# Two transformer stacks on one core: the feed-forward loop with a one-cell silu first and the even tile's low half moved, and rotary keys in two versions with zeros on one half of the rows

### Which function is being tuned?

```python
def swiglu(h, w_gate, w_up, w_down):                    # first stack, twice a layer, F = 2816
    return (jax.nn.silu(h @ w_gate) * (h @ w_up)) @ w_down

# second stack, once a layer
h = rmsnorm(x, ffn_norm[l])
u = h @ ffn_w_up[l]
a, bv = u[..., :D_FF], u[..., D_FF:]
a = causal_dwconv_2(a, ffn_conv_w[l], ffn_conv_b[l])    # three taps over the positions
x = x + (jax.nn.silu(a) * bv) @ ffn_w_down[l]

# second stack, latent attention: 4 heads, blocks of 128 queries
s = (jnp.einsum('bqhd,bkhd->bhqk', qn_b, k_nope)        # 128 features
     + jnp.einsum('bqhd,bkd->bhqk', qr_b, k_rope)).astype(jnp.float32) * scale   # 64 rotary features,
s = jnp.where(mask[None, None], s, jnp.finfo(jnp.float32).min)                   # one key for all heads
p = jax.nn.softmax(s, axis=-1).astype(v.dtype)
```

### What does the change do?

Three edits.
- In the feed-forward loop ScalarE starts every iteration with a silu of one cell, ahead of any wait.
- In the same loop VectorE writes the even tile's low half after it has scaled the odd tile's gate, and not before; the odd tile's low half stays last.
- In the latent attention ScalarE makes a second pair of rotary keys (high and low) with rows 0 to 63 multiplied by 0, in the place of the cosine and sine tables, and then multiplies rows 64 to 127 of the first pair by 0. The scores' rotary matmuls take all 128 rows, with the first pair for even heads and the second for odd ones.

```diff
+    odd_at = top[0]
     mcos = place("mcos", [S])
     msin = place("msin", [S])
+    kr_odd_hi = place("kr_odd_hi", [S], F32R, at=odd_at)
+    kr_odd_lo = place("kr_odd_lo", [S], F32R, at=odd_at + S * 4)
...
-    krrope, qrrope = sig("krrope", 5), sig("qrrope", 8)
+    krrope, qrrope = sig("krrope", 9), sig("qrrope", 8)
...
     def ffn_act(act, f, l, gain, ready, conv, behind=0):
         plain_act(act, f.norm, l, gain, ready, behind)
         with act.Fori(0, KF // 2) as i:
+            act.activation(st[:, 0, 46:47], one[:, 0:1], ACT.Silu)
             for s in range(2):
...
                 v.tensor_tensor(gs[:, s, :], bank[s][:, :], rstd_rows[:, :], ALU.mult).then_inc(f.gate.sem, 1)
+                if s == 1:
+                    v.wait_ge(f.act_hi.sem, f.act_hi(l, tile))
+                    v.tensor_tensor(al[:, bass.ds(i * 2, 1), :], af[:, 0, :], f32(ah[:, bass.ds(i * 2, 1), :]),
+                                    ALU.subtract).then_inc(f.act_lo.sem, 1)
...
-                v.wait_ge(f.act_hi.sem, f.act_hi(l, tile + 1))
-                v.tensor_tensor(al[:, bass.ds(tile, 1), :], af[:, s, :], f32(ah[:, bass.ds(tile, 1), :]),
-                                ALU.subtract).then_inc(f.act_lo.sem, 1)
+                if s == 1:
+                    v.wait_ge(f.act_hi.sem, f.act_hi(l, tile + 1))
+                    v.tensor_tensor(al[:, bass.ds(tile, 1), :], af[:, 1, :], f32(ah[:, bass.ds(tile, 1), :]),
+                                    ALU.subtract).then_inc(f.act_lo.sem, 1)
...
-        pe.wait_ge(krrope.sem, krrope(l, 5))
+        pe.wait_ge(krrope.sem, krrope(l, 9))
 
         def scores(h, t, out):
-            r, q = head_rows(h), slice(t * P, (t + 1) * P)
-            n = (t + 1) * P
+            q, n = slice(t * P, (t + 1) * P), (t + 1) * P
+            k_hi, k_lo = (kr_hi, kr_lo) if h % 2 == 0 else (kr_odd_hi, kr_odd_lo)
             mm3(pe, out[:, 0:n], qn_hi[:, h, q], qn_lo[:, h, q], kn_hi[:, h, 0:n], kn_lo[:, h, 0:n], True, False)
-            return mm3(pe, out[:, 0:n], qr_hi[r, h // 2, q], qr_lo[r, h // 2, q], kr_hi[r, 0:n], kr_lo[r, 0:n],
+            return mm3(pe, out[:, 0:n], qr_hi[:, h // 2, q], qr_lo[:, h // 2, q], k_hi[:, 0:n], k_lo[:, 0:n],
                        False, True)
...
+        def rotary_key_halves():
+            act.wait_ge(krrope.sem, krrope(l, 5))
+            act.wait_ge(qrrope.sem, qrrope(l, 6))
+            for odd, both in ((kr_odd_hi, kr_hi), (kr_odd_lo, kr_lo)):
+                act.activation(odd[:, :], f32(both[:, :]), ACT.Copy, scale=halfcol[:, 1:2]).then_inc(krrope.sem, 1)
+            act.wait_ge(krrope.sem, krrope(l, 7))
+            for both in (kr_hi, kr_lo):
+                act.activation(both[:, :], f32(both[:, :]), ACT.Copy, scale=halfcol[:, 0:1]).then_inc(krrope.sem, 1)
...
-        for i in range(4):
+        for i in range(2):
+            u_high(i)
+        rotary_key_halves()
+        for i in range(2, 4):
             u_high(i)
```

### What did one profiled run look like?

One profiled execution on the slowest core, in us unless ns is written; L12 is line 12 of the kernel. 1 busy time (PEld: TensorE's weight loads), 2 busy tenths in 40 slices (PEclk: granted clock), 3 DMA queues, 4 the chain that ended last, 5 costly groups with the idle time before them and its releaser, 6 DMA issues.

```text
span 3702.9 us, 44229 instructions
## 1 busy us (share of the span) xinstructions
PE 3548.4 (96%) x16768; PEld 2893.1 (78%) x16768; DVE 2023.2 (55%) x2958; ACT 1008.3 (27%) x1670; POOL 1930.3 (52%) x1177
## 2 busy tenths in 40 slices
PE   7999998989999999999898999989999999999998
PEld 6888776878888888876687888867778787777887
DVE  5553697636542454269653554057576525766641
ACT  2120246232110111024623211035433203533310
POOL 5666451436666666644143666631266663236664
PEclk9999999999999999999899999999999999999999
DMA  3323381312233223337031223344122235412232
GB/s 133 97 94 94 96 193 35 127 56 92 97 97 98 97 97 93 100 104 180 29 131 49 94 97 99 95 124 121 40 97 97 88 100 145 114 49 89 97 97 85
DMA packets 106684, 362.43 MB, mean 98 GB/s; under 512 B 14304, under 2 KB 14720, under 8 KB 105856
## 3 DMA queue, kind: packets, MB, share of 16 engines
q1 hardware_dynamic: 91648, 319.41, 26.9%
q0 software_dynamic: 8640, 31.46, 4.6%
q10 hardware_dynamic: 6208, 8.92, 0.9%
HBM read 317.27 MB, written 2.10 MB: 86 GB/s over the span
## 4 chain that ended last, share of the span: by engine, by line
PE 71%; DVE 12%; issue 6%; ACT 6%; DMA 3%; POOL 2%; ACTq 1%; DVEq 0%; SPq 0%; POOLq 0%
PE banks L553 23%; PE banks L554 23%; PE banks L555 23%; DVE diagonals L920 2%; DMA w_raw<-mid 1%; DVE h_lo L902 1%; DVE square_sum L677 1%; ACT probs L983 1%; DVE squares L924 1%; ACTq L647 1%; DMA w_lo<-w_raw 1%; DVE w_lo L594 1%; ACTq L646 1%; ACT diagonals L889 1%; ACT probs L977 1%
## 5 line engine op out<-in xcount | busy, mean ns | idle before, releaser
L589 POOL CAST w_hi<-w_raw 128x1024 fp32r<-128x1024 f32 (+1 forms) x540 | 563.6, 1044 | 1404.0 <-PE banks L555 1297.1
L594 POOL TENSOR_TENSOR w_lo<-w_raw,w_hi 128x1024 fp32r<-128x1024 f32 (+1 forms) x508 | 1235.8, 2433 | 40.6
L553 PE MATMUL banks<-h_hi,w_hi 128*128 128x512 f32 x2928 | 1161.4, 397 | 49.9 <-DVE h_lo L902 21.3
L554 PE MATMUL banks<-h_lo,w_hi 128*128 128x512 f32 x2928 | 1147.7, 392 | 0.0
L555 PE MATMUL banks<-h_hi,w_lo 128*128 128x512 f32 x2928 | 1146.9, 392 | 0.0
L553 PEld LDWEIGHTS banks<-h_hi,w_hi 128*128 128x128 f32 x2928 | 554.4, 189 | 185.9 <-issue 44.7
L555 PEld LDWEIGHTS banks<-h_hi,w_lo 128*128 128x128 f32 x2928 | 554.2, 189 | 117.9
L554 PEld LDWEIGHTS banks<-h_lo,w_hi 128*128 128x128 f32 x2928 | 554.9, 190 | 111.8
L553 PE MATMUL banks<-act_hi,w_hi 128*128 128x512 f32 x1056 | 411.9, 390 | 5.2 <-DVE act_lo L930 4.2
L555 PE MATMUL banks<-act_hi,w_lo 128*128 128x512 f32 x1056 | 411.5, 390 | 0.0
L554 PE MATMUL banks<-act_lo,w_hi 128*128 128x512 f32 x1056 | 411.3, 390 | 0.0
(11 more groups left out here) (391 smaller groups left out, 4335.6 us busy)
## 6 DMA issues: line engine op xcount, KB each, us to landing
w_raw<-gu SPq DMA_DIRECT2D x176, 512.0 KB, 3.5
w_raw<-mid SPq DMA_DIRECT2D x120, 512.0 KB, 3.5
w_raw<-up SPq DMA_DIRECT2D x88, 512.0 KB, 3.5
w_raw<-dn SPq DMA_DIRECT2D x96, 448.0 KB, 3.3
w_raw<-mix SPq DMA_DIRECT2D x62, 512.0 KB, 3.5
w_lo<-w_raw POOLq DMA_DIRECT2D x50, 512.0 KB, 5.1
w_raw<-dn SPq DMA_DIRECT2D x48, 512.0 KB, 3.5
w_raw_third<-mid SPq DMA_DIRECT2D x10, 512.0 KB, 5.0
```

The costliest lines, as they stand in the source:

```text
L553: pe.matmul(out, w_hi, m_hi, start=start, stop=False, skip_group_check=True)
L554: pe.matmul(out, w_hi, m_lo, start=False, stop=False, skip_group_check=True)
L589: g.tensor_copy(wh[:, ch.slot, 0:width], raw_tile(ch, width)).then_inc(Ring.hi[ch.slot], 1)
L594: eng.tensor_tensor(wl[:, ch.slot, 0:width], raw_tile(ch, width), f32(wh[:, ch.slot, 0:width]), ALU.subtract).then_inc(Ring.split[ch.slot], 1)
```

### How long did it take before?

| | |
|---|---|
| time, median of 3 runs | 3700.86 us (3700.54 to 3710.74) |
| profiled execution, its own time | 3704.7 us |
| span of its trace | 3702.9 us |
| TensorE matmul (PE) busy | 3548.4 us, 96% |
| VectorE (DVE) busy | 2023.2 us, 55% |
| GpSimd (POOL) busy | 1930.3 us, 52% |
| ScalarE (ACT) busy | 1008.3 us, 27% |
| mean granted TensorE clock | 0.979 |

### What was expected?

The prediction took TensorE, busy for 96% of the span, to bound the kernel in both places; 10.5 us from the attention plus 6.5 us from the feed-forward made 17 us, so 3684 us, range 3675 to 3693.

### Faster or slower?

Run time stayed within half a per cent, down by 0.44%.

The changed kernel takes 3687.47 us (median of 8 runs, 3684.74 to 3694.22); the kernel before, in the same comparison, 3705.28 us (3700.54 to 3713.58). The ratio is 0.9956, 95% interval 0.9943 to 0.997, so it is faster by 0.44%, about 16 us, with 11 to 21 us in the interval. The ratio is not the quotient of the two medians, which is 0.9952. The profiled execution has a span of 3685.9 us.

What follows compares the result with a forecast made beforehand.

Steps and rivals of the forecast that it cites:

- The feed-forward term: Second stack's feed-forward loops: a shorter VectorE chain saves 4.2 us and 1.3 of each 2.6 us, about 6.5 us.
- the single 4.2 us wait: First of the second stack's convolution loops: VectorE lags, TensorE pays 4.2 us at the last low half; this should go.
- The table load: Convolution feed-forward loop: a 1.28 us ScalarE load stands in every iteration's chain; the first silu moves it before the gate wait.
- The first stack's loops: First stack's feed-forward loops: TensorE has no such waits there, so nothing is gained.
- The attention term: Latent attention: 128 rows throughout save about 0.37 us for each of 32 score tiles, 12 us, counted as 10 to 11.
- The key copies: Before the attention: four added ScalarE copies, about 0.6 us each, fit into 7.9 us of ScalarE idle time, costing nothing.

### Why was the prediction right in the sum and wrong in its terms?

The prediction was 3684 us, 17 us less than the 3701 us measured then, in the range 3675 to 3693. The kernel took 3687.47 us, about 16 us (11 to 21) less than the kernel before in the same comparison, whose median there was 3705.28 us. The sum held by luck: one term was too small, the other too large.

**Main cause.** VectorE no longer stays behind TensorE in the convolution's feed-forward loops of the second stack. Before, it could end a loop so late that TensorE stood 4.2 us for the last low half, and TensorE stood 2.6 us for a bank at each loop's start; behind such waits TensorE's clock could fall. With the two feed-forward edits and the old attention the kernel was 13 us faster (ratio 0.9965, 0.9952 to 0.9979), out of 16. What frees VectorE is the move of the even tile's low half.

**The feed-forward term was too small.** The prediction counted 6.5 us: one wait of 4.2 us, and 1.3 us off each of the two waits of 2.6 us for a bank. Those three amounts came as said. It left out TensorE's clock. Behind the 4.2 us of idleness the granted clock was 0.61 over the next 3.4 us, and 1.00 in the same place without the wait, which cost 1.9 us more. Behind the second layer's 2.6 us wait it was 0.67 over 5.1 us, which cost 1.6 us; behind waits of 1.3 us it stayed at 1.00. From the trace before to the changed one the loops gave TensorE 10.2 us.

**It also took the single 4.2 us wait of one profile for all there is.** VectorE never waits for TensorE in the second layer's loop either, and yet TensorE doesn't wait there. Two other kernels with VectorE's order of before, one with the attention part alone and one with the first silu alone, show the 4.2 us wait in both layers, 8.5 us in all; a third, with 64 and 128 rows in turn, shows it in neither. VectorE can settle at one of two distances. In the five of these eight loops that have the wait, the last low half ends 226.7 to 227.0 us after TensorE starts again behind the bank wait; in the three that have none, 223.7 us. Those three, and none of the five, are the loops in which TensorE's clock fell behind the bank wait, and a slower TensorE lets VectorE catch up. This agreement in eight loops is read from the traces; that the clock decides it was not tested. A loop of the kernel before loses either 6.1 us at its end or 1.6 us at its start, and the edits save 7.4 or 2.9 us of it: 14.8 us for two waits, 10.3 us for one, as in the profile of before. The measured 13 us (8 to 18) holds both.

**The table load was named as what holds VectorE back, and it isn't.** The one-cell silu alone left the time unchanged (1.0008, 0.9999 to 1.0016), and the 4.2 us wait came in both layers, though 1.28 us went out of each iteration's chain. VectorE's operations were stretched by as much: in 130 us of the loop its waiting for ScalarE's bias fell by 7.5 us and its busy time rose by 7.0 us, since its operations that meet GpSimd's low-weight instruction end about 0.55 us after that instruction (the low half took 2.29 us and not 0.69). GpSimd follows TensorE's release of weight buffers, so VectorE is held to TensorE's pace of 21.76 us an iteration at a fixed distance behind. When GpSimd's low weights were left out of these loops, VectorE caught up with nothing else changed, and the kernel was 20 us faster (12 to 29), with that work gone. The move of the even tile's low half alone let VectorE catch up with GpSimd's work in place, in iterations of 16.3 to 16.9 us, and gave 7 us (3 to 11). With the move alone the bank waits were still 2.6 us and the clock fell behind both. With the silu they are 1.3 us and the clock stays at 1.00 behind them. Between the two traces that makes 2.6 us for each loop, 5.2 us in all, most of the step from 7 to 13 us.

**The first stack's loops** were said to gain nothing, as TensorE has no such waits there. The traces show none before or after, and within these loops the matmuls keep their distances in the changed kernel.

**The attention term was too large.** The prediction counted 10.5 us for 128 rows throughout, from 0.37 us for each of 32 score tiles. The price is real: with 64 and 128 rows in turn, 128 further changes, each moving the next start from 0.12 to 0.31 us in a tile of 256 keys, made the kernel 29 to 43 us slower. In the tile that was read, five starts fell from 1.56 to 1.16 us. But the two stretches of score tiles fell from 49.1 to 45.9 us, 6.4 us together. TensorE's busy time in them fell by 9.4 us, not 12, as that tile was among the dearest; and its idle time rose by 3.0 us, in waits for the maximum of the scores (1.7 us, none before) and for the branches' low half (2.0 us after 0.7). The prediction had set aside 1 to 2 us for such waits.

**What of these 6.4 us reached the time is shown in the traces, not in the measured times.** The attention part alone gave a ratio of 0.9998 (0.9988 to 1.0009). In its profiled execution TensorE gained 3.5 us across the attention of each layer, 7.0 us in all, and 1.6 us at the second feed-forward loop's start, where the clock didn't fall; it lost 6.1 us at that loop's end, to the 4.2 us wait and the clock behind it, and it was 1.7 us late before it came to the attention. Whether executions of the two kernels differ so in general was not measured. On top of the feed-forward part the attention part makes 13 us into 16 us, with overlapping intervals. In the changed kernel's profile it gave 3.7 us, since TensorE also waited 4.8 us for the queries' low half just ahead of the attention (1.5 us before). That wait came without the key copies too (2.1 us with the low half moved alone) and didn't appear with the attention part alone, so the copies are not its cause. The other 3.0 us of the 16.9 us between the two profiles lie where nothing was changed.

**The key copies** cost nothing, as said: 0.7 us each, inside ScalarE's idle time, with 1.11 us of it left over.

### What carries over to other kernels?

An engine that never waits for the engine it follows is behind; read that from its waits, and ask what holds it at that distance before shortening its chain. If its operations are stretched beside another engine's that keeps the pace of the first, a small cut disappears in longer operations, and only a cut large enough to catch up counts; moving independent work into a wait, as here, is such a cut. A wait seen in one profile can come or stay away from loop to loop, so look at several traces before counting it, and add what the clock costs behind it. For a saving counted on a single tile, take the sum over all tiles and the next engine's slack before believing the product.

### What did the runs show of the hardware?

- A change between 64 and 128 rows on TensorE costs about 0.1 us on each of two starts when groups of three follow each other, and 0.2 us a start when every matmul changes (0.31 us between starts for 0.12 us). The kernel that changes all the time also ran at a granted clock of 0.81 and 0.75 in its attention stretches, where the kernel before had 1.00, without idle time in TensorE.
- Behind a 4.2 us wait TensorE's granted clock was 0.61 over the next 3.4 us, 9 starts where there are 15 at the full clock.
- Behind a 2.6 us wait for a bank the granted clock was 1.00 over the next 5.1 us in one layer and 0.67 in the other, 23 starts against 15. It fell behind five of the eight such waits in four kernels, and behind none of six waits of 1.3 us.
- VectorE's operation of 0.69 us took 2.29 us when it met GpSimd's 2.40 us instruction, and the iteration's length stayed at 21.76 us from about the third one on while 1.28 us were taken out of VectorE's chain.
